# Depthwise convolution: 16 taps on TensorE and 15 on VectorE in five of eight chunks, with block matrices, first tap and biases made on ScalarE

**Trace summary.** How to read it: one execution, slowest core, us unless ns; L and a number is a source line. 1 busy time by engine, 2 the same in 40 slices (tenths; PEclk the granted TensorE clock), 3 DMA queues, 4 the chain that set the end, 5 groups by cost and what they waited for, 6 DMA issues and landing times.

```text
span 3088.2 us, 51428 instructions
## 1 busy us (share of the span) xinstructions
PE 3043.8 (99%) x21459; PEld 2720.2 (88%) x21459; DVE 2101.6 (68%) x3527; ACT 1307.0 (42%) x1977; POOL 2.3 (0%) x6
## 2 busy tenths in 40 slices
PE   9999999999999999999999999999999999998999
PEld 9999999999999999997888866788887888886999
DVE  6778767667678766667666488666655676567655
ACT  5455555455455555454222232432224222246544
POOL 0000000000000000000000000000000000000000
PEclk9999999999999999999999999999999999999999
DMA  7655555657665556656444365545445454350763
GB/s 213 186 169 183 165 171 176 183 176 208 187 172 177 169 180 176 186 177 195 148 142 142 109 180 175 149 125 148 137 123 149 138 144 143 110 163 28 219 178 110
DMA packets 683488, 494.79 MB, mean 160 GB/s; under 512 B 23679, under 2 KB 677625, under 8 KB 683257
## 3 DMA queue, kind: packets, MB, share of 16 engines
q1 hardware_dynamic: 679673, 486.63, 53.4%
q10 hardware_dynamic: 3584, 4.89, 0.5%
HBM read 486.92 MB, written 3.36 MB: 159 GB/s over the span
## 4 chain that ended last, share of the span: by engine, by line
PE 88%; DVE 6%; ACT 3%; DMA 1%; DVEq 1%; issue 1%; SPq 0%; ACTq 0%
PE ps L756 27%; PE ps L757 27%; PE ps L758 27%; DVE wl L2007 2%; ACT wh L1492 1%; PE ps L1297 1%; DMA raw<-in_ada_w 1%; DVE Pp L1999 1%; DVE Hl L1999 1%; DVE XX L1999 1%; PE ps L855 0%; PE ps L1116 0%; PE ps L917 0%; PE ps L900 0%; ACT Hh L1601 0%
## 5 line engine op out<-in xcount | busy, mean ns | idle before, releaser
L2007 DVE TENSOR_TENSOR wl<-raw,wh 128x1024 fp32r<-128x1024 f32 (+2 forms) x780 | 922.0, 1185 | 699.1 <-ACT wh L1492 697.7
L1492 ACT ACTIVATE wh<-raw 128x1024 fp32r<-128x1024 f32 (+2 forms) x780 | 796.8, 1028 | 1385.0 <-PE ps L758 1351.0
L756 PE MATMUL ps<-Fh,wh 128*128 128x256 f32 (+1 forms) x3280 | 995.1, 303 | 5.0 <-DVE Tt L2414 1.4
L757 PE MATMUL ps<-Fl,wh 128*128 128x256 f32 (+1 forms) x3280 | 989.2, 302 | 0.0
L758 PE MATMUL ps<-Fh,wl 128*128 128x256 f32 (+1 forms) x3280 | 989.1, 302 | 0.0
L756 PE MATMUL ps<-Hh,wh 128*128 128x256 f32 (+1 forms) x2576 | 869.2, 337 | 5.6 <-DVE Hl L1999 3.4
L757 PE MATMUL ps<-Hl,wh 128*128 128x256 f32 (+1 forms) x2576 | 856.5, 332 | 0.0
L758 PE MATMUL ps<-Hh,wl 128*128 128x256 f32 (+1 forms) x2576 | 856.2, 332 | 0.0
L756 PEld LDWEIGHTS ps<-Fh,wh 128*128 128x128 f32 x3280 | 626.7, 191 | 32.4 <-issue 4.9
L758 PEld LDWEIGHTS ps<-Fh,wl 128*128 128x128 f32 x3280 | 626.8, 191 | 22.6
L757 PEld LDWEIGHTS ps<-Fl,wh 128*128 128x128 f32 x3280 | 626.9, 191 | 22.2
(11 more groups left out here) (329 smaller groups left out, 2017.9 us busy)
## 6 DMA issues: line engine op xcount, KB each, us to landing
raw<-in_ffn_w_in SPq DMA_DIRECT2D x176, 512.0 KB, 5.2
raw<-in_ffn_wi SPq DMA_DIRECT2D x176, 512.0 KB, 5.3
raw<-in_ada_w SPq DMA_DIRECT2D x144, 512.0 KB, 4.6
raw<-in_w_in SPq DMA_DIRECT2D x112, 512.0 KB, 4.7
raw<-in_ffn_w_out SPq DMA_DIRECT2D x64, 512.0 KB, 4.5
raw<-in_ffn_wo SPq DMA_DIRECT2D x64, 512.0 KB, 4.6
raw<-in_ffn_w_out SPq DMA_DIRECT2D x32, 384.0 KB, 3.8
raw<-in_ffn_wo SPq DMA_DIRECT2D x32, 384.0 KB, 3.8
```

The costliest lines, as they stand in the source:

```text
L756: nc.tensor.matmul(o, wh[:, u.par, kc, w], xh(kc), start=(kc == 0), stop=False)
L757: nc.tensor.matmul(o, wh[:, u.par, kc, w], xl(kc), start=False, stop=False)
L1492: nc.scalar.activation(tile_of(wh[:, u.par], t, n), tile_of(raw[:, u.slot], t, n), ACT.Copy) \
L2007: V.tensor_tensor(tile_of(wl[:, u.par], t, n), tile_of(raw[:, u.slot], t, n), tile_of(wh[:, u.par], t, n).bitcast(F32), ALU.subtract).then ...
```

**Timings so far.**

- median of 3 runs: 3089.48 us (3088.7 to 3091.39)
- the profiled execution: own time, span: 3090.03 us, 3088.2 us
- TensorE matmul, busy: 3043.8 us (99%)
- TensorE weight load, busy: 2720.2 us (88%)
- VectorE, busy: 2101.6 us (68%)
- ScalarE, busy: 1307.0 us (42%)
- mean granted TensorE clock: 0.999

**Computes.**

```
def conformer_conv(h, pw1_w, pw1_b, dw_w, dw_b, ln_g, ln_b, pw2_w, pw2_b):
    a = h @ pw1_w + pw1_b
    u, g = split(a, 2)
    u = u * sigmoid(g)
    u = depthwise_conv(u, dw_w, width=31, padding=15) + dw_b
    u = layernorm_over_channels(u) * ln_g + ln_b
    return silu(u) @ pw2_w + pw2_b
```

**Modification.**

- PE_QUADS becomes (5, 4, 4, 4, 4, 4, 5, 6): chunks 1 to 5 take 16 taps on TensorE and 15 elsewhere.
- ScalarE makes the block matrices of chunks 1 to 7, one activation of 128 x 32 for each (quad, 32 channels) with the tap as a scale, at the start of a chunk's turn (16, 20 or 24 of them). Only those of chunk 0 stay on VectorE, all in one instruction.
- ScalarE takes the first tap of VectorE's share with the convolution's bias, behind the second high split; VectorE waits for it (`tap_done`) ahead of the third tap, the next one that uses this accumulator.
- ScalarE adds the gated bias to the two streams, behind its load issues.
- TensorE takes `depthwise(1)` ahead of `first_mean`.

```diff
-PE_QUADS = (5, 5, 5, 5, 5, 5, 5, 6)
+PE_QUADS = (5, 4, 4, 4, 4, 4, 5, 6)
...
-        u_written = sem("u_written")
+        u_written, tap_done = sem("u_written"), sem("tap_done")
...
+                if j >= 1:
+                    depthwise(j - 1)
                 if j == 2:
                     first_mean()
-                if j >= 1:
-                    depthwise(j - 1)
...
+            def fill_blocks(j):
+
+                act.wait_ge(blocks_there, 1)
+                if j >= 2:
+                    act.wait_ge(dw_mm, j - 1)
+                for g in range(4):
+                    for q in range(PE_QUADS[j]):
+                        n = QUADS * g + q
+                        ins = nc.scalar.activation(blocks[:, j % 2, n, :], place4[:], ACT.Copy, scale=taps4[:, n, j:j + 1])
+                ins.then_inc(blocks_there, 1)
+
+            def first_tap(u, j):
+
+                tap = QUAD * PE_QUADS[j]
+                act.wait_ge(u_done, j + 1)
+                nc.scalar.activation(two(Pp[:, 0, :]), upad[:, u.par, :, tap:tap + T], ACT.Identity,
+                                     scale=par[:, 3 + tap // 16, (tap % 16) * 8 + j:(tap % 16) * 8 + j + 1],
+                                     bias=par[:, 2, R_DWB + j:R_DWB + j + 1]).then_inc(tap_done, 1)
+
+            def stream_bias(j):
+
+                for s in range(2):
+                    x = XX[:, s, j, :]
+                    nc.scalar.activation(x, x, ACT.Identity, bias=tiny[:, 48 + s * C + j:48 + s * C + j + 1])
+
             for j in range(C):
                 u = Unit(K2_CONV + j)
+                if j >= 1:
+                    fill_blocks(j)
                 hi(u.later(2), 0)
...
                 hi(u.later(2), 1)
+                first_tap(u, j)
                 if j >= 3:
                     conv_squares(j - 3)
...
-                    continue
-                for r in range(2, QUAD):
-                    act.dma_start(shifted_row(j % 2, r), u_shifted(j % 2, r)) \
-                        .then_inc(shifted_in_act[j % 2], 16)
+                else:
+                    for r in range(2, QUAD):
+                        act.dma_start(shifted_row(j % 2, r), u_shifted(j % 2, r)) \
+                            .then_inc(shifted_in_act[j % 2], 16)
+                stream_bias(j)
...
-                place_blocks(j)
+                if j == 0:
+                    first_blocks()
...
-                for tap in range(QUAD * PE_QUADS[j], TAPS):
+                for tap in range(QUAD * PE_QUADS[j] + 1, TAPS):
                     i = tap - QUAD * PE_QUADS[j]
+                    if i == 2:
+                        dve.wait_ge(tap_done, j + 1)
...
-                    if i == 0:
-                        V.tensor_scalar(acc, src, w, par[:, 2, R_DWB + j:R_DWB + j + 1], ALU.mult, ALU.add)
-                    elif i == 1 and j < 2:
+                    if i == 1 and j < 2:
...
-                for s in range(2):
-                    x = (Xx, Xc)[s][:, j, :]
-                    V.tensor_scalar(x, x, tiny[:, 48 + s * C + j:48 + s * C + j + 1], None, ALU.add)
```

More of the change, by code:

```diff
@@ L2639, in centre_first, with first_blocks @@
                 V.tensor_tensor(QK[:, :, 0, :], QK[:, :, 0, :], two(centre[:]), ALU.add).then_inc(cen_done, 1)
[L2641 to L2648, removed]
+            def first_blocks():
+                for r in range(1, QUAD):
+                    V.tensor_tensor(place4[:], (ident[:, 0:32] if r == 1 else place4[:]), ident[:, 32 * r:32 * r + 32], ALU.add)
                     dve.drain()
-                if j >= 2:
-                    dve.wait_ge(dw_mm, j - 1)
-                V.tensor_tensor(blocks[:, j % 2, :, :], taps4[:, :, j:j + 1].to_broadcast([P, QUAD * QUADS, 32]),
+                dve.wait_ge(taps4_mm, 1)
+                V.tensor_copy(taps4[:].rearrange("p n c -> p (n c)"), ps[:, 6, 0:QUAD * QUADS * C])
+                dve.drain()
+                V.tensor_tensor(blocks[:, 0, :, :], taps4[:, :, 0:1].to_broadcast([P, QUAD * QUADS, 32]),
                                 place4[:].rearrange("p (n m) -> p n m", n=1).to_broadcast([P, QUAD * QUADS, 32]), ALU.mult) \
```

**Forecast.** TensorE led the convolution stage before, but ScalarE's chain behind u's write would decide: u(7) 2.3 late, then first tap and biases in the tail, squares 4.0 late, 3090.03 to 3094.0 us; range 3087.5 to 3099.0.

**After the run.** The kernel needs nearly the same time, 0.22% more.

The changed kernel took 3098.27 us (median of 8 runs, 3094.61 to 3100.95) against 3090.43 (8 runs, 3088.70 to 3095.32) of the kernel before: a ratio of 1.0022, 95% interval 1.0014 to 1.0031. That is slower by 7.8 us in the medians and by 6.8 us by the ratio. Slower is clear of noise; whether it is by more than the 0.2% that was set as the bound is not, since the interval begins at 0.14%. The forecast was 3094.0, 4.0 above the profiled run before and within 0.2%, and it gave 0.30 to a time over that bound; its first rival, the falling clock, said 3097.2. The time lies inside the range, near its upper end.

What follows compares the result with a forecast made beforehand.

Steps and rivals of the forecast that it cites:

- first rival: Convolution stage's tail: TensorE's clock falls to half level in a 5.5 us gap, 3.2 if recovering midway: 3097.2; chance 0.32.
- ScalarE's chain behind the write of u: ScalarE, u to u: 8.45 to the issues, issues, biases, split, bank read and tanh, 12.4 us plus the block copies.
- u(5), u(6), u(7): Starts on VectorE of the gated inputs of chunks 5, 6, 7: 1883.0, 1900.0, 1917.9, the last 2.3 late.
- u to ScalarE's issues: ScalarE: 8.45 us from a chunk's u start to its load issues, waiting for u's DMA write; not shortened.
- copies: ScalarE's block copies of 128x32, 0.23 us each: 3.7 for 16, 4.6 for 20, 5.5 for 24 a chunk.
- The estimate from the Trainium skill: ScalarE's block copy by the skill's formula: 0.213 us each, which makes the sum 1.0 less, 3093.0.
- The new period of 14.75: VectorE in chunks 1 to 5: 13.9 us of work plus 0.83 becomes 14.75, still under TensorE's 15.15.
- TensorE's waits: TensorE waits for the shifted rows before the products of chunks 4, 5, 6: 2.6, about 1 and 2 us.
- The tail's sum: ScalarE, last u to chunk 5's squares: 7.3 plus first tap 0.8 and biases 0.82, 8.95 us; squares 4.0 late.
- The likeliest case: Whole kernel: 3094.0, with ScalarE's chain and longer tail making the squares 4.0 us late; chance 0.45.
- Cheap copies: ScalarE's copies at 0.11 us each: its chain drops under 15.1, squares 1.4 early, 3088.6; chance 0.18.
- the whole gain: Third rival: shifted rows and ScalarE are never last, so TensorE's whole 5.9 us comes off, 3084.1; chance 0.05.

Runs made afterwards that it cites:

- Five quads again: The changed kernel with five quads in chunks 1 to 5 again (20 taps on TensorE), all else as changed: 3093.40 us, ratio to before 1.0007.
- the early write: The changed kernel with SyncE's write of u in chunks 4 to 6 put ahead of the weight load: 3090.06 us, ratio to before 1.0000.
- The fillers: The changed kernel with filler matmuls on TensorE, 12 ahead of chunk 4's products and 20 ahead of chunk 5's moments: 3094.70 us, ratio to before 1.0014.
- the kernel before with the early write: The kernel before with SyncE's write of u in chunks 4 to 6 put ahead of the weight load: 3089.82 us, ratio to before 0.9997.
- copies earlier: The changed kernel with block copies for chunks 5 to 7 one turn earlier on ScalarE, ahead of the wait for u's write: 3093.11 us, ratio to before 1.0008.
- short tail: The changed kernel with the last chunk's first tap back on VectorE and its stream biases behind ScalarE's squares: 3095.51 us, ratio to before 1.0014.
- quads alone: The kernel before with only PE_QUADS changed to 5, 4, 4, 4, 4, 4, 5, 6: 3097.24 us, ratio to before 1.0019.
- early and short: The changed kernel with u's write ahead of the weight load, last first tap on VectorE, last stream biases behind the squares: 3084.99 us, ratio to before 0.9984.
- before with the mean late: The kernel before with only the first mean put behind the tap products of chunk 1: 3087.85 us, ratio to before 0.9992.

**Why the prediction came out as it did.**

- **What came is the first rival.** The forecast said 4.0 us more than before, the first rival 7.2; 7.8 were measured in the medians. The time is inside the range because the range reached over the fallen clock.
- **The shape was right.** ScalarE's chain behind the write of u, not TensorE's or VectorE's work, decided from chunk 4 on. Five quads again (the ring without TensorE) and the early write (7.9 us at u(7)) show it.
- **u(5), u(6), u(7)** were to come at 1883.0, 1900.0, 1917.9; they came at 1883.00, 1900.23 and 1917.79, all of them with the 0.37 of the later start in it. That the first fits so closely is luck: u(4) came 0.72 later than said (1867.62 for 1866.9), and the period behind it was 15.38, not 16.1; the next two, 17.23 and 17.56, were to be 17.0 and 17.9. The terms: u to ScalarE's issues 8.06, 8.38 and 8.54 for 8.45; copies 0.212 each for 0.23. The estimate from the Trainium skill, "ScalarE: Activation LUTs" (What ACT_TABLE_LOAD costs), was 0.213, and this trace agrees with its 0.212.
- **VectorE.** The new period of 14.75 measured 14.84; no wait for the first tap appeared (the second tap is followed by 13 taps in 9.69 without a break).
- **TensorE's waits** were to be 2.6, about 1 and 2 at chunks 4, 5, 6. They were 3.8, none and 0.8. TensorE was there at 1878.2 as said, but the rows landed 6.1 behind the first of their orders (1875.68 to 1881.77), not 5.5. The forecast said that these waits add nothing to u. It left out what followed from the first: a clock at half level, products of 5.34 for 3.57 and a bank read that waited 0.56 for TensorE at 1898.94.
- **The tail's sum** said 8.95 from u(7) to the squares; 9.89 were measured. The biases (0.91 for 0.82) and the table load were as said. The first tap was mis-sized: it takes 0.81, but the first issue starts 0.07 behind its start and doesn't wait for its end, so it moved the issues by 0.16 (0.88 behind u(7), 0.72 before). And the eight issues were mis-sized: 6.65 from 1918.67 to 1925.32, 5.15 before, with one pause of 1.22 in the chain behind the second. In the other runs the same issues took 5.1 to 5.4 in all five kernels with five quads, 5.9 to 6.2 in six of seven with four and 5.4 in the seventh; why is open, and the forecast took this term as fixed.
- **The step that failed is the clock.** The likeliest case had TensorE's clock stay full through a gap of 5.5 us; the gap came (5.3), and the clock fell. The products of chunk 7 took 2.04 longer, the moments 0.23, the fillers 0.51: 2.8, where the first rival had put 3.2 for a fall that recovers midway. The fillers show it as a cause: with the gap filled the same products took 5.33. The evidence was in the rows: the longest wait with a full clock was 2.1, and the only stretch with scattered work had a fallen one. A gap of two and a half times the longest one seen gave no reason to put the fall second. Even the 2.1 was one execution's outcome: the same wait, in the attention, was followed by a clock at half level in eight of the thirteen profiles, that of the changed kernel among them (see the end). That idleness throttles the engine to 1.2 GHz, which "TensorE: Matmul & The Clock Gate" of the Trainium skill (What's actually happening) says beside that rival, agrees with this trace: 0.50 behind the wait of 5.3.
- **Cheap copies and the whole gain** fell with the copies' 0.212 and the waits. But nearly the whole gain is there to be had: mean 1.8 and taps 3.4 in the stage (5.3 together at the statistics, 126.70 to 121.39, for the 5.9 of the rival), once the write is early, the tail short and its gap filled; 3084.84 is near the 3084.1 that the third rival named.

The pieces of the stage, 1.85 + 2.58 + 2.63 = 7.06, stand beside 7.84 between the medians and 6.8 by the ratio. This is agreement and no proof, since the pieces are from one execution, the slowest of eight.

**What to carry to other kernels.**

An idle engine is cover for new work only up to its next wait: ask what it waits for, put the work in front of that wait, or make the wait end sooner, before counting its idle time as free. A small transfer that others wait for belongs ahead of the bulk loads in its queue. When a change takes work from the engine that bounds the kernel, look at the gaps that it opens there: a longer gap can cost its clock, and the loss is then paid in instructions that the change never touched. A profile shows one execution: that the clock stayed full behind a wait in it doesn't say that it will the next time.

**What the runs showed of the hardware.**

- The write of u took 5.0 to 5.5 us, from its issue to that of the loads that wait for it, where a weight load (two issues) stood just ahead of it on SyncE, and 2.1 to 2.5 in the same chunks with the early write (1866.97 to 1869.17; 1866.95 to 1869.08 in the kernel before with the early write). Not all is told by this: in chunk 3, with nothing just ahead, it took 2.2 to 2.6 in the kernels with four quads and 2.9 to 4.0 in those with five (1852.71 to 1856.71 in the kernel before).
- Behind each of TensorE's waits of 3.2 to 5.3 us in this stage, in all thirteen profiles, the clock read half level for a while (3.8 and 5.3 after the change, 3.8 with the copies earlier, 3.4 with the write early, 3.8 and 3.2 with the short tail, 3.6 with five quads, 4.4 and 3.5 with the quads alone). Behind 2.1 (copies earlier) and 1.8 (fillers) it stayed full; behind 2.0 (early and short) it fell.
- One and the same wait can end either way. In the attention, outside the change, TensorE waits 2.06 or 2.07 us for ScalarE in every kernel (L1400 in the kernel before). Behind it the clock stayed full in five profiles (before, copies earlier, fillers, before with the write early, before with the mean late) and read half level for 3.4 or 6.8 us in the other eight. At the end of a second wait there, for the weights of the modulation, it fell after 2.5 to 2.8 us in five profiles and after 1.6 in one, and stayed full after 1.6, 2.4 and 2.5 in others. These are the two falls in the attention of the changed kernel (2.07 and 2.54) that the profile of before doesn't have. Why they come in one execution and not in another stays open.
- The time of an execution goes with its mean granted clock, but loosely. Of 33 runs of the kernel before in one batch, 3 had 1.000 and a median of 3089.26, 18 had 0.999 and 3089.99, 8 had 0.998 and 3091.32, and 4 had 0.997 or less and 3093.4. In another batch, of 27 runs, the twelve at 0.998 had 3089.95 and the twelve at 0.999 had 3090.40.
